# Packing the taps of a depthwise convolution into 32-column matmuls fed by shifted copies

## The chip, the cores and the metric

The kernel runs on the 8 cores of one Trainium2 chip. Each core takes 2048 tokens (half of one of the four sequences) and a halo of 128 tokens before them; the cores exchange nothing. The metric is the device time of the slowest core in microseconds (us). The kernel before takes 912.81 us (median of 3 runs, 912.28 to 912.84).

## The reference, cut to what matters

One layer with three gated branches: windowed attention, a convolution module, and cross-attention into memory tokens. The part that is changed is the middle of the convolution branch:

```python
def conformer_conv(u, b_glu, w_dw, b_dw, ln_g, ln_b):
    u = u + b_glu
    a = u[..., :CONV_W] * jax.nn.sigmoid(u[..., CONV_W:])          # CONV_W = 512 channels
    c = lax.conv_general_dilated(a, w_dw, window_strides=(1,), padding=[(CONV_K - 1, 0)],
                                 dimension_numbers=('NWC', 'WIO', 'NWC'),
                                 feature_group_count=CONV_W) + b_dw  # CONV_K = 31
    return jax.nn.silu(layernorm(c, ln_g, ln_b))
```

Each of the 512 channels is convolved in time with 31 taps of its own, and looks only at the past.

## The kernel before, in words

The work goes through stages. Stage 0 normalises the input to `hT` (channels on the partitions, tokens along them). Stage 1 is the windowed attention. Stage 2 is the convolution branch, stage 3 the cross-attention, stage 4 merges the branches, stage 5 projects out and writes.

Every operation goes through `Prog.add` (L98), which keeps for each engine one list in program order and works out the waits itself. It remembers for every page of 64 bytes along a partition the last operation that wrote it and those that have read it since. Which partitions an operation touches does not enter into this (`_ap_runs`, L48): two operations on the same bytes of different partitions count as touching the same page. An operation waits for the last writer of each page that it reads, and for the last writer and the readers of each page that it writes. A DMA counts 16 on a semaphore of the name that it is given, and whoever depends on it waits for that count (L130 to 132, L174). Waits stand in front of the operation in its engine's queue, so what comes behind it waits too.

Stage 2 works on four groups of 512 tokens, `tg` 0 to 3. For each there are three functions:

- `p2_inproj(tg)` (L654): eight units of eight 128x512 matmuls in pairs, gate `w_ug` and value `w_ul`. ACT makes the sigmoid of the gate, and VectorE's scalar_tensor_tensor (L677) writes the product to `aT`, four times, once for each block of 128 channels. Then four more units for the output gate `sgc` (L678 to 681). For `tg` 0 there are 64 matmuls of 30 tokens first, for the halo.
- `p2_conv(tg)` (L683): for each block `c` of 128 channels one tap is one matmul. Its weights are a 128x128 matrix with the tap's 128 values on the diagonal, its moving operand is `aT` shifted by the tap; 31 of them add up in one PSUM bank. Banks 0 and 1 alternate over `c`. ACT reads a finished bank twice (L691, L692: Identity to `cfp`, Square to `csq`), then POOL casts `cfp` to `cbf`.
- `p2_ln(tg)` (L695): eight matmuls with a constant matrix sum over channels; then ACT and VectorE go through the layer norm for each `c`, reading `cfp` once more.

The order is written out: `p2_inproj(0)`, and then for each `tg` `p2_conv(tg)`, `p2_inproj(tg+1)`, `p2_ln(tg)` (L741 to 752). In the last round `p3_units(0)` stands in the place of `p2_inproj`, and the weights `w_qc` and `w_gx` of stage 3 are requested on POOL's queue after `p2_inproj(3)` (L746, L747). `cfp` has one copy, so `p2_conv(tg+1)` cannot hand on its first block before `p2_ln(tg)` has read its last.

The diagonal matrices are made once: those of the blocks 2 and 3 by POOL during stage 1 (L482 to 484, `diagB`), those of the blocks 0 and 1 by VectorE after `p2_inproj(0)` (L738 to 740, `diagA`). With 31 taps and four blocks they take 124 matrices.

Of the kernel before, what the change touches and what calls it, by code (L numbers as in the profile page):

```python
# [8 lines left out]
ALU = mybir.AluOpType  # L9
AF = mybir.ActivationFunctionType  # L10
F32 = DT.float32
BF = DT.bfloat16
# [17 lines left out]
TG = 512  # L30
# [10 lines left out]
C_SINK = C_BPW + 8  # L41
C_HV = C_SINK + 4
C_FG = C_HV + 1
NCONST = C_FG + 1024
NPOS = 128 + 128 + 3


# [197 lines left out]
def build_program(stage=5, debug=False):  # L245
# [22 lines left out]
    def bank(b, lo=0, hi=512):  # L268
        return psum[:, b * 512 + lo:b * 512 + hi]
# [13 lines left out]
    onesm_bf = A.alloc([128], BF)  # L283
    ones_f = A.alloc([128], F32)
    esink = A.alloc([4], F32)
    kmT = A.alloc([4, 256], BF)
    vm = A.alloc([2, 512], BF)
    nhvB = A.alloc([2], F32)
# [8 lines left out]
    def ccol(c, n=1):  # L297
        return consts[:, c:c + n]

    def mm(out, lhsT, rhs, start, stop):  # L300
        P.add("pe", lambda e: e.matmul(out, lhsT=lhsT, rhs=rhs, start=start, stop=stop),  # L301
              reads=[lhsT, rhs], writes=[out])

    def act(out, in_, func, bias=None, scale=None, accum_out=None, extra_reads=()):
        kw = {}
# [18 lines left out]
    def ts(eng, out, in0, s1, op0, s2=None, op1=None):  # L324
        rd = [in0]
        if not isinstance(s1, float):
            rd.append(s1)
        if s2 is not None and not isinstance(s2, float):
            rd.append(s2)
        if op1 is None:  # L330
            P.add(eng, lambda e: e.tensor_scalar(out=out, in0=in0, scalar1=s1, scalar2=None, op0=op0), reads=rd, writes=[out])  # L331
        else:
            P.add(eng, lambda e: e.tensor_scalar(out=out, in0=in0, scalar1=s1, scalar2=s2, op0=op0, op1=op1), reads=rd, writes=[out])
# [59 lines left out]
    wl_n[0] = 2  # L393
    w_ga = wload(win_d[2])
    wmem_sb = A.view(gC_off, [KC, 1024], BF)
    diagB = A.view(gX_off, [2, CONV_K, 128], BF)

    copy("dve", posf, posi)
    act(esink, ccol(C_SINK, 4), AF.Exp)
# [20 lines left out]
    blocks = [(0, 640), (640, 1152), (1152, 1664), (1664, 2176)]  # L420
    xs = [A.alloc([KC, 640], F32), A.alloc([KC, 512], F32)]
    sq = [A.alloc([640], BF) for _ in range(2)]
    lnr = [A.alloc([640], F32) for _ in range(2)]
    rstd = [A.alloc([640], F32) for _ in range(2)]
    P0_END = A.cur
    for bi, (c0, c1) in enumerate(blocks):
        w = c1 - c0
# [30 lines left out]
    if stage >= 1:  # L458
# [10 lines left out]
        memT = A.alloc([KC, 256], F32)  # L469
        sqm = [A.alloc([256], BF) for _ in range(2)]  # L470
        lnm = A.alloc([256], F32)
        rm = A.alloc([256], F32)
        memn = A.alloc([KC, 256], BF)
        assert A.cur <= SCR_END, (A.cur, SCR_END)
        for kc in range(KC):
# [3 lines left out]
                memset("pool", qT[sl_][hf_], 0.0)  # L479
        dma("pool", wmem_sb[:, :, 0:512], wmem_d[:, :, 0:512], "wmemA")  # L480
        dma("pool", wmem_sb[:, :, 512:1024], wmem_d[:, :, 512:1024], "wmemB")
        for c in range(2, 4):  # L482
            for j in range(CONV_K):
                ts("pool", diagB[:, c - 2, j, :], ident, ccol(C_WDW + c * CONV_K + j), ALU.mult)

        def p1_units(tg):
            T0 = tg * TG
# [140 lines left out]
    if stage >= 2:  # L628
        CP = 32
        A.cur = SCR_END - (4 * (CP + NTOK) * 2 + 2 * TG * 4)  # L630
        P2_TOP = A.cur
        aT = A.alloc([4, CP + NTOK], BF)
        sig = [A.alloc([TG], F32) for _ in range(2)]
        A.cur = SCR
        A.limit = P2_TOP
        diagA = A.alloc([2, CONV_K, 128], BF)
        cfp = A.alloc([4, TG], F32)
        cbf = A.alloc([4, TG], BF)
        csq = A.alloc([4, TG], BF)
        m2 = A.alloc([TG], F32)  # L640
        var = A.alloc([TG], F32)
        lnv = A.alloc([TG], F32)
        rsl = A.alloc([TG], F32)
        ytmp = [A.alloc([TG], F32) for _ in range(2)]
        stmp = [A.alloc([TG], BF) for _ in range(2)]
        sgc = [A.alloc([4, TG], BF) for _ in range(2)]
        A.limit = SCR_END
        def diag_of(c, j):
            return diagA[:, c, j, :] if c < 2 else diagB[:, c - 2, j, :]

        pj = [4, 5, 6, 7]
        sgn = [0]

        def p2_inproj(tg):  # L654
            T0 = tg * TG
            c0 = HALO + T0
            sl = tg % 2
            if tg == 0:
                for c in range(4):
                    b = next_pj()  # L660
                    inproj_fm(bank(b, 0, CH), w_ug, c, HALO - CH, CH)
                    s_ = sig[sgn[0] % 2]
                    sgn[0] += 1
                    act(s_[:, 0:CH], bank(b, 0, CH), AF.Sigmoid, bias=ccol(C_BGLU + 4 + c))
                    b2 = next_pj()
                    inproj_fm(bank(b2, 0, CH), w_ul, c, HALO - CH, CH)
                    stt("dve", ytmp[0][:, 0:CH], bank(b2, 0, CH), ccol(C_BGLU + c), s_[:, 0:CH], ALU.add, ALU.mult)
                    ts("dve", aT[:, c, CP - CH:CP], ytmp[0][:, 0:CH], ccol(C_HV), ALU.mult)
            for c in range(4):
                b = next_pj()  # L670
                inproj_fm(bank(b), w_ug, c, c0, TG)
                s_ = sig[sgn[0] % 2]
                sgn[0] += 1
                act(s_, bank(b), AF.Sigmoid, bias=ccol(C_BGLU + 4 + c))
                b2 = next_pj()
                inproj_fm(bank(b2), w_ul, c, c0, TG)
                stt("dve", aT[:, c, CP + T0:CP + T0 + TG], bank(b2), ccol(C_BGLU + c), s_, ALU.add, ALU.mult)  # L677
            for c in range(4):  # L678
                b = next_pj()
                inproj_fm(bank(b), w_gc, c, c0, TG)  # L680
                act(sgc[sl][:, c, :], bank(b), AF.Silu)

        def p2_conv(tg):  # L683
            T0 = tg * TG
            order = [2, 3, 0, 1] if tg == 0 else [0, 1, 2, 3]
            for n_, c in enumerate(order):
                cb = n_ % 2
                for j in range(CONV_K):
                    a0 = CP - CH + T0 + j
                    mm(bank(cb), diag_of(c, j), aT[:, c, a0:a0 + TG], j == 0, j == CONV_K - 1)  # L690
                act(cfp[:, c, :], bank(cb), AF.Identity, bias=ccol(C_BDW + c))  # L691
                act(csq[:, c, :], bank(cb), AF.Square, bias=ccol(C_BDW + c))  # L692
                copy("pool", cbf[:, c, :], cfp[:, c, :])

        def p2_ln(tg):  # L695
            T0 = tg * TG
            sl = tg % 2
            for c in range(4):
                mm(bank(2), onesm_bf, cbf[:, c, :], c == 0, c == 3)
            for c in range(4):  # L700
                mm(bank(3), onesm_bf, csq[:, c, :], c == 0, c == 3)
            act(m2, bank(2), AF.Square)
            tt("dve", var, bank(3), m2, ALU.subtract)
            act(lnv, var, AF.Ln, bias=epsT[:, 1:2])
            act(rsl, lnv, AF.Exp, scale=-0.5)
            for c in range(4):
                y = ytmp[c % 2]
                s2 = stmp[c % 2]
                tt("dve", y, cfp[:, c, :], bank(2), ALU.subtract)
                tt("dve", y, y, rsl, ALU.mult)  # L710
                act(s2, y, AF.Silu, bias=ccol(C_LNB + c), scale=ccol(C_LNG + c))
                tt("dve", gC[:, c, T0:T0 + TG], s2, sgc[sl][:, c, :], ALU.mult)

        qcT = [A.view(SCR + i * 4096, [4, TG], BF) for i in range(2)]
        sgx = [A.view(SCR + 8192 + i * 4096, [4, TG], BF) for i in range(2)]
        p3_started = [False]

        def p3_units(tg):
            T0 = tg * TG
            c0 = HALO + T0  # L720
            sl = tg % 2

            def u_q(hd):
                b = next_pj()
                inproj_fm(bank(b), w_qc_[0], hd, c0, TG)
                copy("dve", qcT[sl][:, hd, :], bank(b))

            def u_g(hd):
                b = next_pj()
                inproj_fm(bank(b), w_gx_[0], hd, c0, TG)  # L730
                act(sgx[sl][:, hd, :], bank(b), AF.Silu)

            return [lambda h=h: u_q(h) for h in range(4)] + [lambda h=h: u_g(h) for h in range(4)]

        w_qc_ = [None]
        w_gx_ = [None]
        p2_inproj(0)
        for c in range(2):  # L738
            for j in range(CONV_K):
                ts("dve", diagA[:, c, j, :], ident, ccol(C_WDW + c * CONV_K + j), ALU.mult)  # L740
        for tg in range(NTG):  # L741
            p2_conv(tg)
            if tg + 1 < NTG:
                p2_inproj(tg + 1)
            if tg == NTG - 2:
                w_qc_[0] = wload(win_d[6])  # L746
                w_gx_[0] = wload(win_d[7])  # L747
            if tg == NTG - 1 and stage >= 3:
                for u in p3_units(0):
                    u()  # L750
                p3_started[0] = True
            p2_ln(tg)
        dump("gC", gC)
        pass
# [137 lines left out]
def _prep_inputs(x, mem, positions, norm_g, w_in, attn_sinks, w_o_attn, b_glu, w_dw, b_dw, ln_g, ln_b,  # L892
# [31 lines left out]
    def pcol(v, n):  # L924
        return np.asarray(v, f32).reshape(n, 128).T
# [5 lines left out]
    wd = np.asarray(w_dw, f32)[0, :, 0, :]  # L931
    for c in range(4):
        cbase[:, C_WDW + c * CONV_K:C_WDW + (c + 1) * CONV_K] = wd[:, c * 128:(c + 1) * 128].T
    cbase[:, C_BDW:C_BDW + 4] = pcol(b_dw[0], 4)
    cbase[:, C_LNG:C_LNG + 4] = pcol(ln_g[0], 4)
    cbase[:, C_LNB:C_LNB + 4] = pcol(ln_b[0], 4)
# [51 lines left out]
```

How the kernel before makes its waits and increments, by code:

```python
            def run(engname, e):  # L160
                seen = {}
                for op in ops:
                    if op.eng != engname:
                        continue
                    need = {}
                    for d in op.deps:
                        p = ops[d]
                        s = p.sem if p.sem is not None else p.eng
                        if p.sigval > need.get(s, 0):
                            need[s] = p.sigval
                    for s, v in need.items():
                        if seen.get(s, 0) >= v:
                            continue
                        e.wait_ge(sems[s], v)
                        seen[s] = v
                    ins = op.emit(e)
                    if op.signal:
                        s = op.sem if op.sem is not None else op.eng
                        ins.then_inc(sems[s], op.inc)
                if engname == "sp":
                    for fi in final_waits:
                        p = ops[fi]
                        s = p.sem
                        if seen.get(s, 0) < p.sigval:
                            e.wait_ge(sems[s], p.sigval)
                            seen[s] = p.sigval
```

## Time and profile before

| | |
|---|---|
| median of 3 runs | 912.81 us |
| the profiled execution | 912.25 us |
| its span on the slowest core | 910.6 us |
| stage 2, from the first matmuls of `p2_inproj(0)` to the last bank of `p2_conv(3)` | some 244 to 461 us |
| TensorE busy, share of the span | 84% |
| ScalarE, VectorE, POOL busy | 37%, 34%, 13% |

The profile is one execution, taken on the slowest core. Its span is the time from the first to the last instruction; the 1.65 us beside it lie around the program. In a timeline row the first number is the start in us from the span's start, the second the length, then the engine, the line of the kernel, the operation and its shape, and in brackets how long the engine stood idle before it and who ended that. PEld is the weight load of TensorE, SPq the queue of SyncE, which issues DMAs and does nothing else here. Rows of the same line come from many places of the kernel, since all matmuls go through one helper (L301), all ACT operations through another (L319).

### The profile page before, as it was taken

How to read it: one execution, taken by the hardware profiler on the slowest of the kernel's cores; microseconds unless marked ns; L12 is line 12 of the kernel's file. 1: busy time of each engine (PE TensorE's matmuls, PEld its weight loads, DVE VectorE, ACT ScalarE, POOL GpSimd, SP SyncE). 2: the span in 40 equal slices, each digit the busy share in tenths (PEclk: the TensorE clock that was granted, in tenths of full speed). 3: DMA queues.
4: the chain of work that ended last, by engine and by line, in shares of the span. 5: the costliest groups of instructions: out<-in, count | busy, mean ns of one | idle time of the engine just before them, and what ended most of it. 6: DMA issues, size and time to landing. Idle time of an engine off the chain costs nothing.

```text
span 910.6 us, 12149 instructions; the slowest of 8 cores (906.8 to 910.6 us)
## 1 busy us (share of the span) xinstructions
PE 761.7 (84%) x4136; PEld 354.4 (39%) x4136; DVE 307.1 (34%) x525; ACT 341.4 (37%) x588; POOL 116.8 (13%) x161
## 2 busy tenths in 40 slices
PE   0349879888599989989894986799999999999980
PEld 0014445455344434434341332344444444444430
DVE  3273333341340130201214332333333333334554
ACT  1551463637521342434325776322222222223332
POOL 1059400000000000010001000011111111121111
PEclk9999999999799999999997997899999999999995
DMA  8975200005000000004002910001020220064663
GB/s 175 248 200 79 48 1 1 2 2 93 2 1 1 1 1 1 0 1 93 1 0 39 160 33 1 0 13 35 1 47 1 47 47 1 1 92 129 237 236 138
DMA packets 17324, 50.29 MB, mean 55 GB/s; under 512 B 1520, under 2 KB 6768, under 8 KB 15088
## 3 DMA queue, kind: packets, MB, share of 16 engines
q0 software_dynamic: 8912, 30.41, 17.4%
q1 hardware_dynamic: 8352, 19.10, 6.8%
q8 instruction: 35, 0.57, 0.2%
q14 instruction: 25, 0.20, 0.1%
HBM read 63.14 MB, written 8.39 MB: 79 GB/s over the span
## 4 chain that ended last, share of the span: by engine, by line
PE 67%; ACT 12%; DVE 9%; issue 6%; DMA 5%; DVEq 0%; ACTq 0%; POOL 0%; SPq 0%; POOLq 0%
PE psum L301 67%; ACT arena L319 10%; DVE arena L322 7%; DMA arena<-win 3%; ACT L319 2%; DMA arena<-xT 2%; DVE arena L339 1%; DVE arena L343 1%; DVEq L174 0%; ACTq L174 0%; SPq L432 0%; POOL arena L353 0%; POOL arena L346 0%; POOLq L154 0%; POOL arena L387 0%
## 5 line engine op out<-in xcount | busy, mean ns | idle before, releaser
L301 PE MATMUL psum<-arena 128*128 128x512 bf16 (+3 forms) x4136 | 761.7, 349 | 126.1 <-ACT arena L319 56.9
L301 PEld LDWEIGHTS psum<-arena 128*128 128x128 bf16 (+1 forms) x4136 | 354.4, 102 | 532.9 <-issue 183.4
L319 ACT ACTIVATE arena<-psum 128x512 bf16<-128x512 f32 (+1 forms) x260 | 146.2, 598 | 286.1 <-PE psum L301 255.2
L322 DVE TENSOR_TENSOR arena<-psum,arena 128x512 f32<-128x512 f32 (+2 forms) x116 | 88.7, 764 | 132.8 <-PE psum L301 126.0
L319 ACT ACTIVATE arena<-arena 128x512 f32<-128x512 f32 (+6 forms) x150 | 89.9, 607 | 109.2 <-DVE arena L322 69.6
L322 DVE TENSOR_TENSOR arena<-arena 128x512 f32<-128x512 f32 (+2 forms) x102 | 64.0, 627 | 171.9 <-ACT arena L319 165.1
L319 ACT ACTIVATE arena<-psum,arena 128x128 f32<-128x128 f32 (+2 forms) x122 | 54.0, 506 | 111.7 <-PE psum L301 111.2
L339 DVE SCALAR_TENSOR_TENSOR arena<-psum,arena 128x512 f32<-128x512 f32 (+2 forms) x52 | 37.0, 712 | 162.0 <-PE psum L301 94.9
L322 POOL TENSOR_TENSOR arena<-arena 128x512 f32<-128x512 f32 x32 | 40.4, 1263 | 287.9 <-DVE arena L339 287.9
L319 ACT ACT_TABLE_LOAD x40 | 51.3, 1283 | 55.6 <-PE psum L301 39.6
L339 DVE SCALAR_TENSOR_TENSOR arena<-arena 128x512 bf16<-128x512 f32 (+3 forms) x56 | 47.0, 891 | 66.3 <-ACT arena L319 66.3
L343 DVE CAST arena<-psum 64x512 bf16<-64x512 f32 (+3 forms) x81 | 46.1, 580 | 55.8 <-PE psum L301 55.2
L343 POOL CAST arena<-arena 128x512 bf16<-128x512 f32 x16 | 9.8, 613 | 235.4 <-ACT arena L319 235.4
L331 POOL TENSOR_SCALAR arena<-arena 128x128 bf16<-128x128 bf16 x62 | 37.2, 613 | 0.0
L353 POOL DMA_DIRECT2D arena<-win x14 | 7.9, 567 | 113.5 <-PE psum L301 113.2
L353 POOL DMA_DIRECT2D out<-arena x16 | 8.6, 538 | 69.9 <-DVE arena L339 69.9
L331 DVE TENSOR_SCALAR arena<-arena 128x128 bf16<-128x128 bf16 (+3 forms) x94 | 15.7, 244 | 1.0
L346 POOL MEMSET arena<- 128x2048 bf16 (+3 forms) x9 | 7.7, 892 | 52.3 <-DVE arena L339 51.7
L322 DVE TENSOR_TENSOR arena<-arena,psum 128x512 f32<-128x512 f32 x16 | 10.9, 680 | 0.0
L353 POOL DMA_DIRECT2D arena<-wo x3 | 1.6, 535 | 30.3 <-DVE arena L322 30.3
L343 DVE CAST arena<-arena 128x259 f32<-128x259 int32 x1 | 0.3, 296 | 8.1 <-DMA arena<-pos 8.1
L319 ACT ACTIVATION_READ_ACCUMULATOR arena<-arena 128x1 f32 x16 | 3.0, 188 | 0.0
(8 smaller groups left out, 5.8 us busy)
## 6 DMA issues: line engine op xcount, KB each, us to landing
arena<-win POOLq DMA_DIRECT2D x14, 1024.0 KB, 10.0
arena<-xtok SPq DMA_DIRECT2D x16, 512.0 KB, 4.2
out<-arena POOLq DMA_DIRECT2D x16, 512.0 KB, 3.4
arena<-xT SPq DMA_DIRECT2D x24, 256.0 KB, 5.9
arena<-wo POOLq DMA_DIRECT2D x3, 1024.0 KB, 16.4
arena<-xT SPq DMA_DIRECT2D x8, 320.0 KB, 26.8
arena<-wmem POOLq DMA_DIRECT2D x2, 1024.0 KB, 17.6
arena<-wout POOLq DMA_DIRECT2D x2, 1024.0 KB, 16.2
```

What stands on the lines that cost most here:

```text
L301: P.add("pe", lambda e: e.matmul(out, lhsT=lhsT, rhs=rhs, start=start, stop=stop), reads=[lhsT, rhs], writes=[out])
L319: P.add("act", lambda e: e.activation(out=out, in_=in_, func=func, **kw), reads=rd, writes=wr)
L322: P.add(eng, lambda e: e.tensor_tensor(out=out, in0=in0, in1=in1, op=op), reads=[in0, in1], writes=[out])
L331: P.add(eng, lambda e: e.tensor_scalar(out=out, in0=in0, scalar1=s1, scalar2=None, op0=op0), reads=rd, writes=[out])
L339: P.add(eng, lambda e: e.scalar_tensor_tensor(out=out, in0=in0, scalar=scalar, in1=in1, op0=op0, op1=op1), reads=rd, writes=[out])
L343: P.add(eng, lambda e: e.tensor_copy(out=out, in_=in_), reads=[in_], writes=[out])
L346: P.add(eng, lambda e: e.memset(out, val), writes=[out])
L353: P.add(eng, lambda e: e.dma_start(out=out, in_=in_), reads=rd, writes=wr, dsem=sem, final=final)
```

## The change

The convolution is regrouped. A block of 128 channels is now four quarters `m` of 32 channels. For each group of 512 tokens a new tile `Rt` holds, for every quarter, four copies of its 32 channels of `aT`, stacked on the 128 partitions and shifted by 0, 1, 2 and 3 tokens. One matmul then covers four taps of 32 channels: its weights are 128 rows by 32 columns, its result goes to the 32 PSUM partitions of the quarter, and it is placed at column `32*m` of the array. Eight such steps (`jj`, the 32nd tap is zero) cover 31 taps. A group of tokens takes 4 x 8 x 4 = 128 matmuls of 128x32 weights and 512 tokens, in place of 124 of 128x128; in program order the four quarters stand next to each other.

The copies are made by 16 DMAs for each group of tokens, issued on SP's queue between the value products and the output gate's units of `p2_inproj(tg)`. Each moves 32 partitions x 4 blocks x 540 tokens in bf16 (128 rows of 1080 bytes, 135 KB) from `aT` to `Rt`. The four shifts of one quarter share a semaphore (`R0` to `R3`). `Rt` has one copy. The weights `Lw` replace `diagA` and `diagB`: 96 of them are made by POOL in stage 1, 32 by VectorE after `p2_inproj(0)`, each 128x32. The constants grow by 128 columns. Some small tiles move or shrink to make room (`sgc` goes to the unused half of `gX`'s place, `lnr` and `rstd` lose some columns).

```diff
@@ constants and tiles
-NCONST = C_FG + 1024
+C_WR = C_FG + 1024
+NCONST = C_WR + 128
+    E32 = A.alloc([32], BF)
-    diagB = A.view(gX_off, [2, CONV_K, 128], BF)
+    Lw = A.view(gX_off, [16, 8, 32], BF)
@@ stage 1, POOL
-        for c in range(2, 4):
-            for j in range(CONV_K):
-                ts("pool", diagB[:, c - 2, j, :], ident, ccol(C_WDW + c * CONV_K + j), ALU.mult)
+        tt("pool", E32, ident[:, 0:32], ident[:, 32:64], ALU.add)
+        tt("pool", E32, E32, ident[:, 64:96], ALU.add)
+        tt("pool", E32, E32, ident[:, 96:128], ALU.add)
+        for cg in range(4, 16):
+            for jj in range(8):
+                ts("pool", Lw[:, cg, jj, :], E32, ccol(C_WR + cg * 8 + jj), ALU.mult)
@@ stage 2
-        diagA = A.alloc([2, CONV_K, 128], BF)
+        RW = 544
+        Rt = A.alloc([4, 4, RW], BF)
-        sgc = [A.alloc([4, TG], BF) for _ in range(2)]
+        sgc = [A.view(gX_off + 8192 + i * 4096, [4, TG], BF) for i in range(2)]
+        memset("pool", Rt[:, :, :, RW - 8:RW], 0.0)
@@ p2_inproj, between the products (L677) and the output gate (L678)
+            s0 = CP - CH + T0
+            for m in range(4):
+                for r in range(4):
+                    L_ = 540 if r < 3 else 539
+                    dma("sp", Rt[r * 32:(r + 1) * 32, :, m, 0:L_], aT[m * 32:(m + 1) * 32, :, s0 + r:s0 + r + L_], "R%d" % m)
@@ p2_conv
-            order = [2, 3, 0, 1] if tg == 0 else [0, 1, 2, 3]
-            for n_, c in enumerate(order):
-                cb = n_ % 2
-                for j in range(CONV_K):
-                    a0 = CP - CH + T0 + j
-                    mm(bank(cb), diag_of(c, j), aT[:, c, a0:a0 + TG], j == 0, j == CONV_K - 1)
+            for c in range(4):
+                cb = c % 2
+                for jj in range(8):
+                    for m in range(4):
+                        mm(bank(cb)[m * 32:(m + 1) * 32, :], Lw[:, 4 * c + m, jj, :], Rt[:, c, m, 4 * jj:4 * jj + TG],
+                           jj == 0, jj == 7, tile_position=(0, 32 * m))
@@ after p2_inproj(0), VectorE
-        for c in range(2):
-            for j in range(CONV_K):
-                ts("dve", diagA[:, c, j, :], ident, ccol(C_WDW + c * CONV_K + j), ALU.mult)
+        for cg in range(4):
+            for jj in range(8):
+                ts("dve", Lw[:, cg, jj, :], E32, ccol(C_WR + cg * 8 + jj), ALU.mult)
```

## Rows read from the trace of the kernel before

**Rows 1.** The head of the page: span and cores.
```profile
span 910.6 us, 12149 instructions; the slowest of 8 cores (906.8 to 910.6 us)
```

**Rows 2.** Busy time of each engine by stretch of stage 2, instructions in brackets.
```profile
250.50:265.30 14.80, 14.80 (x66) 6.53 (x65) 3.13 (x6) 2.75 (x4) 0.00 (x0) 0.95 0.00 0
272.30:298.30 26.00, 26.00 (x122) 11.69 (x121) 3.11 (x20) 3.81 (x7) 1.84 (x3) 1.00 0.00 1
320.80:337.30 16.50, 13.25 (x62) 5.75 (x60) 7.55 (x13) 8.47 (x11) 0.59 (x1) 1.00 0.01 1
337.30:352.60 15.30, 15.29 (x63) 6.55 (x64) 0.00 (x0) 2.29 (x4) 1.25 (x3) 0.89 0.00 0
352.60:373.50 20.90, 20.90 (x98) 9.50 (x97) 3.00 (x4) 8.40 (x12) 0.61 (x1) 1.00 0.00 1
```
(After the stretch and its length: PE, PEld, DVE, ACT, POOL, the granted TensorE clock, the share of the DMA engines and GB/s.)

**Rows 3.** The timeline of stage 2: products, bank readers and the stall between.
```profile
264.58 0.75 DVE L339 SCALAR_TENSOR_TENSOR arena<-psum,arena 128x512 bf16<-128x512 f32 x1 [2.70 <-PE psum L301]
265.25 10.16 DVE L331 TENSOR_SCALAR arena<-arena 128x128 bf16<-128x128 bf16 x62
...
298.30 1.27 ACT L319 ACTIVATE arena<-psum,arena 128x512 f32<-128x512 f32 x2 [5.44 <-PE psum L301]
...
337.31 51.11 PE L301 MATMUL psum<-arena 128*128 128x512 bf16 x228 [3.25 <-ACT arena L319]
...
352.65 1.27 ACT L319 ACTIVATE arena<-psum,arena 128x512 f32<-128x512 f32 x2 [5.44 <-PE psum L301]
...
366.55 0.75 DVE L339 SCALAR_TENSOR_TENSOR arena<-psum,arena 128x512 bf16<-128x512 f32 x1 [2.77 <-PE psum L301]
...
390.27 2.40 ACT L319 ACTIVATE arena<-psum,arena 128x512 f32<-128x512 f32 x4
...
461.41 1.27 ACT L319 ACTIVATE arena<-psum,arena 128x512 f32<-128x512 f32 x2 [5.43 <-PE psum L301]
```

**Rows 4.** Chain that ended last (first row) and timeline: TensorE at three paces.
```profile
581.25 264.35 PE psum L301 x1224
...
337.69 0.15 PEld L301 LDWEIGHTS psum<-arena 128*128 128x128 bf16 x1 [0.28 <-issue]
...
338.11 0.15 PEld L301 LDWEIGHTS psum<-arena 128*128 128x128 bf16 x1 [0.28 <-issue]
...
236.93 1.09 PE L301 MATMUL psum<-arena 128*64 128x128 bf16 x32 [1.98 <-DVE arena L322]
```

**Rows 5.** DMAs on SP's queue: timeline, tile xtok, queues from 820 to 910 us.
```profile
1.07 0.38 SPq L353 DMA_DIRECT2D arena<-consts  x1
1.51 0.42 SPq L353 DMA_DIRECT2D arena<-pos  x1
...
846.65 1.22 DVE L322 TENSOR_TENSOR arena<-psum,arena 128x1024 f32<-128x1024 f32 x1
...
848.00 0.33 SPq L353 DMA_DIRECT2D arena<-xtok  x1
...
L353 SPq DMA_DIRECT2D arena<-xtok x16: 327/328/369, 824.1 to 888.6; - x16
...
DMA to landing us min/median/max: 3.3/4.2/5.7
...
q1 hardware_dynamic: 2304, 8.39, 26.3%
```
(The tile's row has min/median/max of the issue in ns; the queue's row has packets, MB and the share of 16 engines' time.)

**Rows 6.** The weights for stage 3: timeline, and queues from 392 to 447 us.
```profile
421.27 0.53 POOL L353 DMA_DIRECT2D arena<-win  x1 [12.20 <-PE psum L301]
...
q0 software_dynamic: 288, 2.10, 20.1%
```

**Rows 7.** POOL's timeline in stage 1, and the DMA issue of the constants.
```profile
64.66 37.20 POOL L331 TENSOR_SCALAR arena<-arena 128x128 bf16<-128x128 bf16 x62
...
203.44 1.05 POOL L353 DMA_DIRECT2D arena<-win  x2 [101.01 <-PE psum L301]
...
arena<-consts SPq DMA_DIRECT2D x1, 598.5 KB, 6.2
```

More of the change, by code:

```diff
@@ L298, in ccol, with mm @@
         return consts[:, c:c + n]
-    def mm(out, lhsT, rhs, start, stop):
-        P.add("pe", lambda e: e.matmul(out, lhsT=lhsT, rhs=rhs, start=start, stop=stop),
-              reads=[lhsT, rhs], writes=[out])
+    def mm(out, lhsT, rhs, start, stop, tile_position=None):
+        if tile_position is None:
+            P.add("pe", lambda e: e.matmul(out, lhsT=lhsT, rhs=rhs, start=start, stop=stop),
+                  reads=[lhsT, rhs], writes=[out])
+        else:
+            P.add("pe", lambda e: e.matmul(out, lhsT=lhsT, rhs=rhs, start=start, stop=stop, tile_position=tile_position),
+                  reads=[lhsT, rhs], writes=[out])
     def act(out, in_, func, bias=None, scale=None, accum_out=None, extra_reads=()):
@@ L422, in build_program @@
     sq = [A.alloc([640], BF) for _ in range(2)]
-    lnr = [A.alloc([640], F32) for _ in range(2)]
-    rstd = [A.alloc([640], F32) for _ in range(2)]
+    lnr = [A.alloc([640], F32), A.alloc([512], F32)]
+    rstd = [A.alloc([640], F32), A.alloc([512], F32)]
     P0_END = A.cur
@@ L471, in build_program @@
         lnm = A.alloc([256], F32)
-        rm = A.alloc([256], F32)
+        rm = lnm
         memn = A.alloc([KC, 256], BF)
@@ L645, in build_program @@
         stmp = [A.alloc([TG], BF) for _ in range(2)]
-        sgc = [A.alloc([4, TG], BF) for _ in range(2)]
+        sgc = [A.view(gX_off + 8192 + i * 4096, [4, TG], BF) for i in range(2)]
         A.limit = SCR_END
-        def diag_of(c, j):
-            return diagA[:, c, j, :] if c < 2 else diagB[:, c - 2, j, :]
+        memset("pool", Rt[:, :, :, RW - 8:RW], 0.0)
         pj = [4, 5, 6, 7]
@@ L933, in _prep_inputs @@
         cbase[:, C_WDW + c * CONV_K:C_WDW + (c + 1) * CONV_K] = wd[:, c * 128:(c + 1) * 128].T
+    for cg in range(16):
+        for jj in range(8):
+            for r in range(4):
+                j = 4 * jj + r
+                if j < CONV_K:
+                    cbase[r * 32:(r + 1) * 32, C_WR + cg * 8 + jj] = wd[j, cg * 32:(cg + 1) * 32]
     cbase[:, C_BDW:C_BDW + 4] = pcol(b_dw[0], 4)
```

## The prediction

> **What bounds the kernel now.** I read the head of the page, then the busy times by stretch of stage 2, then its timeline. The span is 910.6 us [rows 1]; the profiled execution took 912.25 us, 0.56 under the median of 912.81, and the sum below is made against 912.25. In stage 2 TensorE is the bound: it is busy for the whole of the stretches in which products and convolution run (first, second and fifth row of [rows 2]), and no DMA moves anything there. It pauses in one place per group of tokens: the third block of `p2_conv` waits 3.25 us for ACT (337.31 in [rows 3]), which has to come through `p2_ln` of the group before. After it TensorE's granted clock is 0.89 over 15.3 us [rows 2], that is 3.4 us at the lower of its two levels (1.2 GHz in place of 2.4).
>
> For the sum I take the moment when ACT begins on the last bank of a convolution as the mark of a group: 298.30, 352.65 and, for the last one, 461.41 [rows 3]: 54.4 us per group. Of these the convolution's own matmuls are 124 at 0.216 us (264.35 us for 1224 [rows 4]), 26.8 us. From the mark to the end of the last product, when `aT` is complete, it is 14.65 us (352.65 to 366.55 + 0.75 [rows 3]). From the mark to the end of `p2_ln`'s work on ACT it is 37.6 us (390.27 [rows 3]).
>
> **What is removed, and what the tiled convolution costs.** The change has 128 matmuls per group, four of which may run side by side on 32 columns each. The nearest row is the attention's product with V: 32 matmuls of 128 tokens on 64 columns, halves alternating in pairs, take 1.09 us [rows 4]; one after the other they would need 32 x 0.216 / 4 = 1.73 us. So two halves do run at once. That four quarters do so no row shows. The bounds are four abreast (32 steps), two abreast (64) and none (128). I take four: the pair that the trace has comes near to its full factor (a part of the 1.09 us is the end of the last matmul alone). TensorE will have stood idle for over 3.25 us (below), so the first 3.4 us go at the lower level, where weight loads follow each other in 0.42 us [rows 4]: 8 steps, then 24 at 0.216 us, 8.6 us, and 0.2 to the mark: 8.8. ACT's 1.27 us per bank [rows 3] stay under the 1.7 us of a block.
>
> The Trainium skill, "TensorE: Matmul & The Clock Gate", Part 3, gives a measured 2.38x for three column tiles and 3.07x for four row tiles, less than the full factor. No run here shows it for four columns; by 3.07x a group would take 2.1 us more, an estimate from that page, and the sum 8 us more.
>
> **What is added: a chain of 16 DMAs in front of every convolution.** The four shifts of a quarter write the same bytes of different partitions, and the pages know no partitions. So the second waits until the first has landed, the third for the second, the fourth for the third. The wait stands on SP's queue, in front of everything behind it, the next quarters too. Only from the fourth shift of one quarter to the first of the next is there no wait. So the 16 take 13 links one after the other (3 per quarter, and the last landing) and three plain issues of 0.44 us (1.07 to 1.51 [rows 5]): D = 13 L + 1.3.
>
> A link L is a wake-up, an issue and a landing. SP issues 0.13 us after VectorE's result (846.65 + 1.22 to 848.00 [rows 5]). The landing of the 512 KB loads takes 3.3 us at least; their packets take 164 ns (26.3% of 16 engines' 90 us, over 2304 [rows 5]), eight per engine, 1.3 us. So 2.0 us are not data. The new DMAs are 135 KB, hence 0.35 us of data at the same rate, and L is 0.13 + 2.0 + 0.35 = 2.48. The trace has no copy from SBUF to SBUF. Its source is nearer than memory: with 0.5 us saved, which no row supports or excludes, L is 1.98. Its 32 partitions at either end may get half the rate of 128: then L is up to 2.83. I take 2.25, about the middle of the first two, since nothing says how much of the saving comes: D is 30.6 us, between 27.0 and 38.1.
>
> The Trainium skill, "SBUF — State Buffer", section Door 1, says that a DMA's bandwidth depends on how many of 16 ports its partitions reach, and that 32 partitions in a row reach eight. That speaks against this change; no run here shows such a transfer. By it the data take 0.70 us, and the time is that of the second rival.
>
> What can hide the chain? It begins when `aT` is complete, with the output gate's 32 matmuls (6.9 us) and `p2_ln`'s eight still to come on TensorE. Then TensorE waits. Behind it wait the next group's products, since `p2_conv` stands before them. `p2_ln` ends 37.6 us after the mark, the chain 14.65 + 0.13 + 30.6 = 45.4 us after it, so the old stall is covered and what is late next is the chain. Only with D under 22.8 us would `p2_ln` end last.
>
> **The sum.** Group 0: the last product ends at 264.58 + 0.75 = 265.33 [rows 3], so its mark comes at 265.33 + 0.13 + D + 8.8 = 274.3 + D. Each further group takes 14.65 + 0.13 + D + 8.8 = 23.6 + D. The last mark is at 345.0 + 4 D, against 461.41: the change is 4 D - 116.4, +6.0 us at D = 30.6. What follows (`p3_units(0)` and on) moves along.
>
> Beside it:
> - In the last group the request for `w_gx` goes out at 421.27 [rows 6], as the chain of DMAs would begin. Two such loads keep all DMA engines busy for 20.1% of 55 us [rows 6], 5.5 us each. How two queues share is not shown: 0 to 8 us, I take 5, nearly the load's whole length, as its packets would stand between the chain's.
> - The constants are 64 KB longer, ahead of the first tokens: at most 64 / 598.5 of 6.2 us [rows 7], 0.7; I take 0.3.
> - POOL makes 96 weights in place of 62 of 613 ns. By row length they cost a quarter, by a fixed price the same: 15 to 59 us from 64.66, and POOL next has something to wait for at 203.44 after 101 us of idle time [rows 7]: nothing. A weight load behind them is late by at most 22 us and used after 244. VectorE's 32 take at most 5.2 us (10.16 for 62 [rows 3]) beside a wait of 30: nothing; without that cover, 5 us once. POOL's clearing of the edge of `Rt` comes some 20 us before the first DMA: nothing.
>
> Together +6.0 + 5 + 0.3 = +11.3 us: 912.25 + 11.3 = 923.5. The saving is real, 18 us of matmuls per group, and the chain of waits eats it.
>
> **The rivals.**
> 1. *The links are short.* Break-even is 4 D = 111.1, D = 27.8, L = 2.04. Under it the kernel is faster, by 52 us for one microsecond of L. For it: the bound of 1.98, and a source in SBUF; against it: the smallest landing in the trace less its data. At 1.9 the time is 905. Chance 0.22 for faster by over 0.2%, and 0.09 that it comes out within 0.2% of no change (912.81 +- 1.8, about what a measurement of this kernel can tell).
> 2. *Half the rate at both ends.* L = 0.13 + 1.75 + 0.70 = 2.58, D = 34.8: 912.25 + 139.4 - 111.1 = 940.5; with nothing saved 953. Chance 0.15.
> 3. *The quarters don't run side by side.* Two abreast: 3.4 + 56 x 0.216 = 15.5 us in place of 8.6, four times, 951. None: 29.3 us, 1006. Against it: [rows 4]. Chance 0.08.
> 4. *The change doesn't chain.* If the 16 DMAs followed each other by issue alone, they would end after 16 x 0.44 + 2, 9 us; then `p2_ln` would gate each group, the third block starting 39.0 us after the mark as it does now (298.30 to 337.31 [rows 3]), with 16 steps of 5.1 us and 0.2 behind it: 44.3 in place of 54.4, three times, and 17 us in group 0: 866. The bookkeeping by pages speaks against it. Chance 0.03.
>
> **How the numbers follow.** The forecast, links of 2.07 to about 2.5 us, has 0.43: 923.5. Slower is 0.43 + 0.15 + 0.08 = 0.66, the same 0.09, faster 0.22 + 0.03 = 0.25. The range goes from 905 (L = 1.9) to 945 (L = 2.67); outside lie rivals 3 and 4, a corner of rival 2 and of rival 1.
>
> **What would show it.** Right: SP's 16 DMAs of a group spread over some 31 us, each issue but four about 0.1 us behind a landing; TensorE idle for about 23 us ahead of each convolution, waiting for a DMA; then 128 matmuls in 8.6 us with the granted clock low at their start; 54 us from mark to mark. Group 0 would be about 6 us later than before at its mark, the groups 1 and 2 within a microsecond of their old length, the last one some 5 us longer. Wrong: landings under 1.9 us; issues of one quarter closer than a landing; convolutions of 15 us or more; or a wait for ACT in front of the third block, as now. The step that I trust least is L, with 13 links in four groups behind it.

## The result, and the profile after

| | before | after |
|---|---|---|
| median, same chip | 912.47 us (910.61 to 913.38, 8 runs) | 944.45 us (943.38 to 945.77, 8 runs) |
| the profiled execution | 912.25 us | 945.18 us |
| its span on the slowest core | 910.6 us (core 7) | 943.6 us (core 3) |
| TensorE busy | 761.7 us | 692.9 us |

The changed kernel is slower: 1.0353 times the time before, 95% interval 1.0342 to 1.0364, some 32 us. The forecast was 923.5 us, 11.3 us slower; the time lies in the range at its upper end, and almost three times as far from no change as forecast. In some executions the cores of one die show a lower granted clock and take longer, and every time and ratio below is of executions without that (two of the six of the first experiment, whose rows are from an undisturbed core).

What TensorE waited for between 240 and 520 us (us in total, times, longest), and the second line of the page's part on the chain that ended last:

```profile
PE psum L307 <- DMA arena<-arena: 111.4, 16, 8.9
PE psum L304 <- DVE arena L328: 7.2, 2, 3.9
...
PE psum L304 53%; DMA arena<-arena 14%; ACT arena L325 8%; DVE arena L328 5%; PE psum L307 4%; DMA arena<-win 3%; DMA arena<-xT 1%; ACT L325 1%; DVE arena L345 1%; SPq L359 1%; DVE arena L349 1%; DVEq L175 0%; ACTq L175 0%; SPq L175 0%; POOL arena L359 0%
```

L307 is the tiled convolution's matmul, `arena<-arena` are the new copies. The tiled convolution waits 16 times, four for each group of tokens, and only for them; the wait for ACT that stood here before [rows 3] is gone. On SP's queue the wait for earlier copies stands 48 times, three for each quarter (us in total, times, longest):

```profile
SPq L175 <- DMA arena<-arena: 95.8, 48, 8.2
```

The timeline of TensorE in groups 0 and 1:

```profile
276.15 0.38 PE L307 MATMUL psum<-arena 128*32 128x512 bf16 x1 [4.44 <-DMA arena<-arena]
284.32 0.59 PE L307 MATMUL psum<-arena 128*32 128x512 bf16 x1 [7.79 <-DMA arena<-arena]
292.74 0.58 PE L307 MATMUL psum<-arena 128*32 128x512 bf16 x1 [7.84 <-DMA arena<-arena]
300.95 9.14 PE L307 MATMUL psum<-arena 128*32 128x512 bf16 x125 [7.63 <-DMA arena<-arena]
310.03 22.62 PE L304 MATMUL psum<-arena 128*128 128x512 bf16 x104
...
359.89 9.94 PE L307 MATMUL psum<-arena 128*32 128x512 bf16 x125 [7.68 <-DMA arena<-arena]
```

One matmul runs as soon as a quarter is complete, the next waits for the next quarter, 8.2 to 8.4 us later. When the fourth is there, the other 125 take 9.14 us. From the chain that ended last (start, length): the first copy of each group, the links behind the first one of group 0 with a plain issue (SPq) between them, and TensorE's last matmuls in the groups 2 and 3:

```profile
265.80 2.65 DMA arena<-arena
...
268.51 2.40 DMA arena<-arena
...
270.98 2.42 DMA arena<-arena
...
273.46 0.58 SPq L359
...
274.10 2.42 DMA arena<-arena
...
325.05 2.50 DMA arena<-arena
...
384.80 2.50 DMA arena<-arena
...
420.44 8.69 PE psum L307 x125
...
444.19 8.79 DMA arena<-arena
...
485.12 8.77 PE psum L307 x125
```

So D, from the first copy's issue to TensorE's start on the fourth quarter, is 35.2, 34.8, 35.6 and 40.9 us. The marks (ACT's start on the last bank, as in [rows 3]) are these:

```profile
310.19 1.26 ACT L325 ACTIVATE arena<-psum,arena 128x512 f32<-128x512 f32 x2 [0.46 <-PE psum L307]
...
369.96 1.26 ACT L325 ACTIVATE arena<-psum,arena 128x512 f32<-128x512 f32 x2 [0.50 <-PE psum L307]
...
429.27 1.26 ACT L325 ACTIVATE arena<-psum,arena 128x512 f32<-128x512 f32 x2 [0.51 <-PE psum L307]
...
493.99 1.26 ACT L325 ACTIVATE arena<-psum,arena 128x512 f32<-128x512 f32 x2 [0.46 <-PE psum L307]
```

The first comes 11.9 us later than in [rows 3], and the groups after it take 59.8, 59.3 and 64.7 us in place of 54.4. The last mark is 32.6 us later; the profiled execution 32.9 us longer. Outside stage 2 the difference comes to 0.3 us.

The copies themselves (issue in ns: min/median/max; landing in us: min/median/max; packets, MB and the share of 16 engines from 245 to 520 us), to set beside [rows 5]:

```profile
L359 SPq DMA_DIRECT2D arena<-arena x64: 585/586/741, 265.8 to 482.5; - x64
...
DMA to landing us min/median/max: 2.4/2.4/8.8
...
q1 hardware_dynamic: 9216, 8.85, 14.6%
```

Of the 9216 packets 1024 carry only the count (16 for each of the 64 copies; they take 9 ns each in the trace). The other 8192 take (0.146 x 16 x 275 us - 9 us) / 8192 = 77 ns each.

### The profile page after: what moved, and what is told of

Same layout as the page of the kernel before. It is cut to its first block, busy times and chain, and to the rows that moved or that the text cites. A ratio compares the mean times of both kernels' runs of the same rounds, so it can differ in the third digit from the quotient of the medians.

```text
span 943.6 us, 12298 instructions; the slowest of 8 cores (937.1 to 943.6 us)
## 1 busy us (share of the span) xinstructions
PE 692.9 (73%) x4152; PEld 325.0 (34%) x4152; DVE 300.8 (32%) x495; ACT 341.4 (36%) x588; POOL 114.4 (12%) x199
## 4 chain that ended last, share of the span: by engine, by line
PE 57%; DMA 19%; ACT 9%; DVE 6%; issue 6%; SPq 1%; DVEq 0%; ACTq 0%; POOL 0%; POOLq 0%
PE psum L304 53%; DMA arena<-arena 14%; ACT arena L325 8%; DVE arena L328 5%; PE psum L307 4%; DMA arena<-win 3%; DMA arena<-xT 1%; ACT L325 1%; DVE arena L345 1%; SPq L359 1%; DVE arena L349 1%; DVEq L175 0%; ACTq L175 0%; SPq L175 0%; POOL arena L359 0%
## 5 line engine op out<-in xcount | busy, mean ns | idle before, releaser
L304 PE MATMUL psum<-arena 128*128 128x512 bf16 (+3 forms) x3640 | 650.1, 343 | 116.6 <-DVE arena L328 50.2
L304 PEld LDWEIGHTS psum<-arena 128*128 128x128 bf16 (+1 forms) x3640 | 305.0, 102 | 460.8 <-issue 167.4
L307 PE MATMUL psum<-arena 128*32 128x512 bf16 x512 | 43.1, 456 | 111.4 <-DMA arena<-arena 111.4
L328 POOL TENSOR_TENSOR arena<-arena 128x512 f32<-128x512 f32 (+1 forms) x35 | 41.8, 1193 | 319.2 <-DVE arena L345 318.9
L307 PEld LDWEIGHTS psum<-arena 128*32 128x32 bf16 x512 | 20.0, 111 | 134.5 <-issue 129.3
L337 POOL TENSOR_SCALAR arena<-arena 128x32 bf16<-128x32 bf16 x96 | 33.2, 375 | 0.2 <-POOL arena L328 0.2
L337 DVE TENSOR_SCALAR arena<-arena 128x32 bf16<-128x32 bf16 (+3 forms) x64 | 10.0, 229 | 1.0
(10 smaller groups left out, 10.3 us busy)
```

The lines of the kernel that those rows point to most:

```text
L328: P.add(eng, lambda e: e.tensor_tensor(out=out, in0=in0, in1=in1, op=op), reads=[in0, in1], writes=[out])
```

## The experiments

The first two ask whether the chain is the cause, the next two what the tiled convolution is worth by itself, and the last four what makes a link 2.5 us long. The diffs are cut to the lines that matter. A time without a range is one execution; the kernel before takes 912.9 and 910.6 us on the two chips of these runs, so differences under some 3 us are not read.

**The same copies in another order.**

```diff
-            for m in range(4):
-                for r in range(4):
+            for r in range(4):
+                for m in range(4):
```

> The same 64 copies, waits, matmuls and bytes as the changed kernel; only the order on SP's queue is turned: the outer loop goes over the four shifts, the inner one over the four quarters, so that three other copies stand between a copy and the one that waits for it. Theory (what costs the time is that 13 links of some 2.5 us stand one behind the other): a round of four issues takes 4 x 0.63 us, about as long as one link, so the 16 copies take some 12.5 us in place of 35; then the layer norm gates the groups again (44 us from mark to mark in place of 59) and the total is about 871 us. Rival A (the copies are bound by what they move, 35 us of traffic whatever the order): D stays near 35 us and the total near 944. Rival B (the wait for the copies was only a cover for something else in stage 2): D falls but the total stays above 905.

Measured: 0.957 times the kernel before on the same chip (0.955 to 0.959), some 874 us. Swapping two lines turns 3.5% slower into 4.3% faster. Rivals A and B fall: all bytes, waits and matmuls are still there. TensorE's waits on core 3, 240 to 440 us:

```profile
PE psum L307 <- DMA arena<-arena: 27.7, 12, 11.5
PE psum L307 <- ACT arena L325: 9.5, 2, 5.2
```

SP is left with 3 waits for earlier copies, 8.2 us in all. The two waits for ACT are those of the groups 1 and 2. The longest wait for a copy, 11.5 us, is in group 3, where the load of `w_gx` runs beside the copies.

**The waits taken out, the order kept.** The copies of one quarter write different partitions, so the waits between them guard nothing; the convolution still waits for the count of all four.

```diff
+        if together:
+            deps = {d for d in deps if self.ops[d].sem != dsem}
...
-                    dma("sp", Rt[r * 32:(r + 1) * 32, :, m, 0:L_], aT[m * 32:(m + 1) * 32, :, s0 + r:s0 + r + L_], "R%d" % m)
+                    dma("sp", Rt[r * 32:(r + 1) * 32, :, m, 0:L_], aT[m * 32:(m + 1) * 32, :, s0 + r:s0 + r + L_], "R%d" % m, together=r > 0)
```

> The changed kernel in its own order, quarter by quarter, but the second to fourth shift of a quarter do not wait for the one before (they write other partitions; the convolution waits for the sum of all four as before). Theory (the waits make the chain, and only they): 16 issues of 0.63 us and one landing of 2.5 us, D about 12.7 us, like the run ordered by shift: its fast time of 874 us within 3 us, and TensorE waits for ACT again in the groups 1 and 2. Rival (16 copies in flight get in each other's way): 128 KB in 0.6 us would be over what the queue moves, landings of 4 us and more, D of 17 us or more; the layer norm would still hide it in the groups 1 and 2, total 878 to 885 us.

Measured: 871.91 us (871.26 to 873.1), ratio 0.957 (0.954 to 0.959). The theory holds, within 3 us of the run before. TensorE in groups 0 and 1:

```profile
277.74 9.68 PE L309 MATMUL psum<-arena 128*32 128x512 bf16 x125 [2.43 <-DMA arena<-arena]
...
316.19 5.46 PE L309 MATMUL psum<-arena 128*32 128x512 bf16 x61 [2.37 <-DMA arena<-arena]
...
326.55 5.32 PE L309 MATMUL psum<-arena 128*32 128x512 bf16 x64 [4.90 <-ACT arena L327]
```

SP's 16 issues of group 0, and the marks:

```profile
264.44 11.03 SPq L361 DMA_DIRECT2D arena<-arena  x16
...
287.52 1.27 ACT L327 ACTIVATE arena<-psum,arena 128x512 f32<-128x512 f32 x2 [0.78 <-PE psum L309]
...
332.05 1.27 ACT L327 ACTIVATE arena<-psum,arena 128x512 f32<-128x512 f32 x2 [0.72 <-PE psum L309]
...
376.56 1.27 ACT L327 ACTIVATE arena<-psum,arena 128x512 f32<-128x512 f32 x2 [0.58 <-PE psum L309]
...
420.96 1.27 ACT L327 ACTIVATE arena<-psum,arena 128x512 f32<-128x512 f32 x2 [0.46 <-PE psum L309]
```

SP has no wait for an earlier copy left. D is 13.3 us in group 0, and the median landing 2.8 us, not the 4 of the rival. In the groups 1 and 2 the third block waits for ACT again, 4.9 and 5.05 us, as in the kernel before: there the layer norm is what ends last. The marks are 44.4 to 44.5 us apart, as rival 4 of the prediction had it (44.3). In group 3 that is chance: TensorE waits there for the copies, not for ACT. Beside the load of `w_gx` their 16 issues take 15.7 us and a landing 9.2.

**The copies made for the first group only.**

```diff
-            for m in range(4):
+            for m in range(4 if tg == 0 else 0):
```

> The changed kernel with the copies made for the first group of tokens only; the groups 1 to 3 convolve the first group's data again, so this part of the result is left out. It shows what the tiled convolution is worth without a chain in front of it. Theory: group 0 ends 12 us later than in the kernel before, as in the changed kernel; the groups 1 to 3 have no wait for a DMA, the convolution's first two blocks run right after the layer norm's matmuls and the third waits for ACT, 44 us from mark to mark against 54.4: 912 + 12 - 30 = 894 us. Rival (the tiled matmuls themselves or ACT behind them cost the time): the groups stay at 55 us or more and the total above 920.

Measured: 896.49 us, beside 894 expected. TensorE in group 1, with nothing to wait for but ACT:

```profile
331.79 3.64 PE L307 MATMUL psum<-arena 128*32 128x512 bf16 x64
348.45 6.57 PE L307 MATMUL psum<-arena 128*32 128x512 bf16 x64 [13.03 <-ACT arena L325]
```

64 matmuls in 3.64 us right behind other work are 57 ns each, where one alone needs 216: four run side by side, the full factor nearly. TensorE then waits 13 us for the layer norm. The second half takes 6.57 us, at a granted clock of 0.55. So the tiled convolution leaves more time than the layer norm lets the kernel use: as the order stands, some 10 us per group are all that can be had without touching `p2_ln`.

**Quarters one after the other**, on top of the order by shift:

```diff
-                for jj in range(8):
-                    for m in range(4):
+                for m in range(4):
+                    for jj in range(8):
```

> As the run ordered by shift, but in the convolution the loop over the four quarters is the outer one and that over the eight steps the inner one: matmuls that follow each other go to the same 32 columns. Theory (quarters run side by side only when they stand next to each other in program order): 128 matmuls one after the other, some 29 us per group in place of 8.7, 57 us from mark to mark, total about 929 us. Rival (TensorE finds the free columns by itself): as the run ordered by shift, about 871 us.

Measured: 893.29 us, between the two. The groups 0 and 3:

```profile
274.74 18.42 PE L307 MATMUL psum<-arena 128*32 128x512 bf16 x128 [5.03 <-DMA arena<-arena]
...
424.86 16.89 PE L307 MATMUL psum<-arena 128*32 128x512 bf16 x128 [11.61 <-DMA arena<-arena]
```

17 to 18 us are neither 29 (none abreast) nor 9 (four): with 3.3 and 3.7 us at the lower level (granted clock 0.91 and 0.89) they are about two abreast. Both readings were too simple. The weight loads at the start of group 3 show what happens:

```profile
424.83 0.14 PEld L307 LDWEIGHTS psum<-arena 128*32 128x32 bf16 x2 [12.07 <-issue]
425.24 0.15 PEld L307 LDWEIGHTS psum<-arena 128*32 128x32 bf16 x1 [0.28 <-issue]
...
426.52 0.15 PEld L307 LDWEIGHTS psum<-arena 128*32 128x32 bf16 x3 [0.28 <-issue]
426.93 0.17 PEld L307 LDWEIGHTS psum<-arena 128*32 128x32 bf16 x2 [0.26 <-issue]
```

The first four matmuls start one by one, a step of 0.43 us apart; from the fifth on (426.52) two start together, and only the last four of the group are alone again. So matmuls on the same columns take turns, and a quarter begins when four matmuls of the one before are still to come: 16 quarters of four steps and four more are 68 steps, 14.7 us at 0.216. That the second of two is of the next quarter is inferred from this count, since the rows don't name the columns. The order of the loops costs 8 us a group in the groups 0 and 3, and 19 us in all.

**Half the bytes in a row.**

```diff
-                    L_ = 540 if r < 3 else 539
+                    L_ = 270
```

> The changed kernel with its chain, but every copy moves only the first 270 of 540 tokens of a row (the other half of the tile is zero, so half of the convolution's input is left out). 13 links in four groups: 0.1 us of a link is 5.2 us of the total. Theory A (the data of a link go at half rate, 0.7 us and more of its 2.48): a link gets 0.35 us shorter, packets of some 40 ns in place of 78, total about 926 us. Theory B (the data go at the full rate that the 512 KB loads have, and the rest is fixed): 0.17 us shorter, about 935 us. Theory C (a packet has a fixed price at this size): no change, 944 us.

Measured: 927.15 us; theory A, to some 1 us. The queue and the landings of this run, and of the three that follow, 245 to 520 us (KB each, median us to landing):

```profile
q1 hardware_dynamic: 9216, 4.43, 7.1%
arena<-arena SPq DMA_DIRECT2D x64, 67.5 KB, 2.1
```

Packets take 37 ns by the same working as above, and a link is shorter by what its packets are: 8 x (77 - 37) = 0.32 us.

**128 partitions in place of 32 x 4 blocks**, same bytes, same rows:

```diff
-                    dma("sp", Rt[r * 32:(r + 1) * 32, :, m, 0:L_], aT[m * 32:(m + 1) * 32, :, s0 + r:s0 + r + L_], "R%d" % m)
+                    dma("sp", Rt[:, 0, m, 0:L_], aT[:, 0, s0 + r:s0 + r + L_], "R%d" % m)
```

> The changed kernel with its chain of 64 copies of the same size and the same row length (128 rows of 1080 bytes), but each copy goes from 128 partitions to 128 partitions of one block instead of 32 partitions x 4 blocks; the convolution then reads mostly zeros, so this part of the result is left out, and its first matmul waits for all copies. Theory A (32 partitions at either end halve the rate): packets of about 43 ns in place of 79, 0.35 us less in each link. With it the form loses a dimension: if the issue of 0.59 us and the first packet at 1.18 us after it come from that (the 512 KB loads have 0.33 and about 0.94), another 0.25 us: L about 1.9 and a total of 913 us; if they come from the 128 rows, L is 2.13 and the total 926 us. Theory B (row length or the source in SBUF make the packets slow, not the partitions): packets stay at 79 ns and the total is at 931 or 944 us.

```profile
q1 hardware_dynamic: 9216, 8.85, 9.2%
arena<-arena SPq DMA_DIRECT2D x48, 135.0 KB, 2.0
```

Packets of the same 1080 bytes take 48 ns in place of 77: theory A, at 1.6 times the rate rather than 2. The total, 886.34 us, cannot be read as meant: these copies need only the first product, so the chain starts some 11 us earlier in each group, which was overlooked. From its first issue at 253.89 to the convolution at 283.39 it takes 29.5 us in place of 35.2, 0.44 us a link. Of these 0.23 are the packets, and 0.12 the issue, which takes 465 ns in place of 586.

**32 partitions, one run of 4320 bytes each.**

```diff
+                    o_, i_ = RtF[r * 32:(r + 1) * 32, m * 4 * RW:m * 4 * RW + 2160], hTF[m * 32:(m + 1) * 32, s0 + r:s0 + r + 2160]
```

> As the run with 128 partitions, but the other way round: each copy stays on 32 partitions and becomes one run of 4320 bytes per partition (32 rows, nothing strided), the same bytes; the copied data are not the convolution's, so its result is left out. Theory A (partitions set the rate): the data still take 0.7 to 0.9 us (packets of some 330 ns, two per engine); if the dimension or the number of rows makes the issue longer, the issue falls to 0.33 us and the first packet to 0.94: L about 2.25, total about 931 us. Theory B (the number of rows or their length sets the rate): the data take 0.35 us and L is 1.7 to 1.9, total 905 to 913 us.

```profile
q1 hardware_dynamic: 3072, 8.85, 14.2%
arena<-arena SPq DMA_DIRECT2D x64, 135.0 KB, 2.3
```

Measured: 938.77 us, nearest to theory A (931). The engines are busy as long as with the 1080-byte rows (14.2% and 14.6%) for the same bytes, so the rows' length does not set the rate. The form saves 0.1 us a link, less than expected.

**Sources on a boundary, unshifted.**

```diff
-                    dma("sp", Rt[r * 32:(r + 1) * 32, :, m, 0:L_], aT[m * 32:(m + 1) * 32, :, s0 + r:s0 + r + L_], "R%d" % m)
+                    dma("sp", Rt[r * 32:(r + 1) * 32, :, m, 0:L_], aT[m * 32:(m + 1) * 32, :, T0:T0 + L_], "R%d" % m)
```

> The changed kernel with its chain, but all copies read from the group's first token on (a 64-byte boundary) instead of from 2 to 5 tokens further; the convolution is then of unshifted data, so its result is wrong in that part. Theory A (the bytes' alignment does not matter, the partitions do): packets at 79 ns, total 944 us. Theory B (sources that begin at 2, 4 or 6 bytes past a boundary cost extra): shorter packets, up to 0.35 us per link, down to 926 us.

```profile
q1 hardware_dynamic: 9216, 8.85, 14.6%
arena<-arena SPq DMA_DIRECT2D x48, 135.0 KB, 2.4
```

Measured: 942.61 us, and the packets take as long as before: no change. In the changed kernel the sources begin 4 to 10 bytes past a boundary (2 to 5 tokens), not 2 to 6. Their alignment has no part in it.

## Why the prediction came out so

**The mechanism stood.** The waits that the bookkeeping by pages puts between copies that don't touch each other make a chain of 13 links; with the waits or the order changed the 32 us loss becomes a gain of some 39. The wait for ACT was covered, as forecast; group 0 pays most (11.9 us), the last one (10.3) more than the middle ones (5.4 and 4.9, where the forecast had them within one).

**What failed is the size of one term of the link L: the data.** The prediction gave the eight packets of a copy 0.35 us, "at the same rate" as the loads; they take 0.62. The terms of L, and the sum:

| term | forecast | measured |
|---|---|---|
| wake-up | 0.13 us | 0.06 (2.48 from issue to issue where a landing is 2.42) |
| landing less its packets | 1.75 | 1.8 (2.42 - 0.62) |
| eight packets | 0.35 | 0.62 (8 x 77 ns) |
| a plain issue | 0.44 | 0.64 (group 0) |
| D, groups 0 to 2 | 30.6 | 35.2, 34.8, 35.6 |
| more of it in group 3 beside `w_gx` | 5 | 5.7 |
| convolution to the mark | 8.8 | 9.2, 10.1, 8.8, 8.9 |
| last mark | +11.0 | +32.6 |

The forecast scaled the packets from loads that go to all 128 partitions [rows 5] by their bytes, with half the rate at hand as a bound (0.70). Measured, they come near that bound: 0.62 us, and the run on 128 partitions gets 0.39 with the same rows. That is 3.5 of the 4.6 us that D is over in group 0.

The rate of the loads itself was read nearly right. The mean of 164 ns [rows 5] takes in 256 packets that carry only the count (9 ns each); the 2048 others take 184 ns on average and 159 in the median. By these 135 KB at the full rate are 0.34 to 0.39 us. What was wrong is to give that rate to 32 partitions.

The 1.75 us beside the data came out at 1.8, but by luck. In the packets' own records the load with the landing of 3.3 us (issued at 824.14) has its first packet 0.94 us after the start of the issue, its last one ends 2.0 us later, and it lands 0.34 us after that: 1.3 us are not data, not 2.0. A copy has 1.18, 0.9 and 0.3. Its issue is 0.26 us longer, and its eight packets of 0.62 us spread over 0.9, as the 16 engines don't begin at the same time. A saving for a source in SBUF shows nowhere in this: the first packet comes 0.6 us behind the end of the issue in both.

The plain issue is longer because the issue of these copies takes 586 ns, where that of a plain load takes 328 [rows 5]. In group 0 the 13 links average (35.2 - 3 x 0.64) / 13 = 2.56 us, 0.31 over the forecast, 4.0 us, and 0.6 for the issues. Over four groups the longer D is 19 of the 21.6 us that the last mark is off; 1.8 more are the four convolutions. A sum in which one number is taken 52 times should have been given the width of that number, and its likeliest value by the row nearest in shape. The rival "half the rate at both ends" with L = 2.58 and 940.5 us comes nearest to what happened, 4 us under the time.

The Trainium skill, "SBUF — State Buffer", section Door 1, speaks of eight ports for 32 partitions in a row. The runs agree in kind: same bytes, 77 ns against 48. They show a factor of 1.6.

**Point by point.**
- *Four quarters abreast*: right. 125 matmuls take 8.7 to 9.9 us, 8.6 forecast; the clock accounts for the rest. The stretches of the convolution in the groups 0 and 1 (columns as in [rows 2], the granted clock third from the end):

```profile
300.90:310.10 9.20, 9.14 (x126) 5.19 (x127) 0.00 (x0) 3.80 (x6) 1.84 (x3) 0.82 0.01 2
359.90:369.90 10.00, 10.00 (x126) 4.69 (x127) 0.00 (x0) 3.80 (x6) 1.84 (x3) 0.71 0.01 2
```

  0.82 over 9.2 us is 3.3 us at the lower level, as reckoned; 0.71 over 10 is 5.8, so after a wait of the same length (7.6 and 7.7 us) it lasted longer in group 1. The factor of 3.07 that the Trainium skill, "TensorE: Matmul & The Clock Gate", Part 3, gives for four row tiles is not what four column tiles show here: 57 ns against 216 are 3.8.
- *POOL's weights*: right that they cost nothing. A row of a quarter the length costs 0.6 of the time, 96 take 33.2 us in place of 37.2 [rows 7]:

```profile
L337 POOL TENSOR_SCALAR arena<-arena 128x32 bf16<-128x32 bf16 x96 | 33.2, 375 | 0.2 <-POOL arena L328 0.2
```

- *The load of `w_gx` in group 3*: 5 forecast, 5.7 measured; it is the first link, which takes 8.79 us in place of 2.5.
- *Rival 4* (no chain, 866): the run without the waits has 872; D is 13.3 us there and not 9, since 16 issues take 11 us, but the layer norm gates the groups 1 and 2 either way. Group 0 gains 11 us rather than 17.

## What to carry to other kernels

Before costing a set of copies, write down which of them wait for which, as the program's own bookkeeping will have it: a tracker that sees bytes but not partitions turns independent copies into a chain, and an order in which others stand between a copy and its waiter costs nothing to choose. In such a chain nothing overlaps, so what is priced is the fixed 1.8 us, the packets at the rate of the partitions that the copy touches, and the number of links. And a faster stage is worth only what the next wait behind it leaves: here 10 of 18 us a group, until the layer norm is moved.

## What the runs showed of the hardware that was not expected

- A copy between 32 partitions and 32 others moves at a rate 1.6 times lower than the same bytes between 128 and 128 (77 against 48 ns for a packet of 1080 bytes); row length (1080 or 4320 bytes) and the source's alignment (4 to 10 bytes past a boundary of 64, or on it) make no difference to that. Which of the two ends sets it was not tried.
- The first packet of a copy comes 0.60 us behind the end of its issue in each of the three forms (1.18, 1.06 and 1.11 us after its start for issues of 586, 465 and 507 ns), and the landing 0.31 to 0.34 us behind its last packet.
- SP's issue of a copy depends on its form: 328 ns for a plain load [rows 5], and from SBUF to SBUF 465 ns for 128 x 540, 507 for 32 x 2160 and 586 for 32 x 4 x 540. 16 of the last are over 9 us of issue alone.
- Matmuls on 32 columns overlap about two abreast even where eight in a row go to the same columns (17 to 18 us for 128), a quarter begun four matmuls before the one ahead ends, and nearly fully when the columns alternate (8.7 to 9.9 us).
